# Layer normalisation of the SGU values ahead of the GLA output norm on VectorE

**Profile.** The page is one execution under the profiler, slowest core; times in us unless marked ns, Lnnn a source line. Parts: engine busy times, 40 slices in busy tenths (PEclk is TensorE's granted clock), DMA queues, the critical chain, the costliest instruction groups (busy, mean ns, idle before and its releaser), DMA issues. The chain is left out here.

```text
span 2798.0 us, 36961 instructions
## 1 busy us (share of the span) xinstructions
PE 2629.6 (94%) x13748; PEld 2374.3 (85%) x13748; DVE 1045.6 (37%) x1635; ACT 881.7 (32%) x1781; POOL 555.1 (20%) x642
## 2 busy tenths in 40 slices
PE   7999999659999699999999999999699999987998
PEld 5789999647777599999999999999588888876887
DVE  4200000257885454444343434443421243324332
ACT  4411111124443443333333333333322142214332
POOL 2100000135774311111111111110000012321222
PEclk9999999758999799999999999999899999998999
DMA  4311221424442411111111111111643476543221
GB/s 151 93 61 59 71 75 63 104 97 131 137 137 95 151 42 56 38 57 36 54 39 51 42 48 48 43 54 55 185 121 103 124 234 197 167 128 124 85 84 42
DMA packets 270523, 257.54 MB, mean 92 GB/s; under 512 B 15830, under 2 KB 232422, under 8 KB 270406
## 3 DMA queue, kind: packets, MB, share of 16 engines
q1 hardware_dynamic: 270444, 256.51, 29.8%
HBM read 179.20 MB, written 77.26 MB: 92 GB/s over the span
## 5 line engine op out<-in xcount | busy, mean ns | idle before, releaser
L1861 PE MATMUL up_acc<-xh,up_wh 128*128 128x416 f32 x1760 | 619.6, 352 | 0.0
L1861 PE MATMUL up_acc<-xl,up_wh 128*128 128x416 f32 x1760 | 616.5, 350 | 0.0
L1861 PE MATMUL up_acc<-xh,up_wl 128*128 128x416 f32 x1760 | 616.1, 350 | 0.0
L1788 DVE SCALAR_TENSOR_TENSOR up_conv<-up_up,ffn_features,up_conv 128x416 f32<-128x416 f32 (+1 forms) x440 | 284.1, 646 | 570.4 <-ACT up_conv L1705 558.2
L1861 PEld LDWEIGHTS up_acc<-xh,up_wl 128*128 128x128 f32 x1760 | 330.1, 188 | 4.2
L1861 PEld LDWEIGHTS up_acc<-xl,up_wh 128*128 128x128 f32 x1760 | 330.8, 188 | 2.8
L1861 PEld LDWEIGHTS up_acc<-xh,up_wh 128*128 128x128 f32 x1760 | 329.9, 187 | 2.9
L2165 PE MATMUL down_acc<-down_wh,down_sh 128*128 128x512 f32 x748 | 293.2, 392 | 24.1 <-DVE down_sl L2096 24.1
L1699 ACT ACTIVATE up_up<-up_acc 128x416 f32<-128x416 f32 (+1 forms) x220 | 113.2, 515 | 606.3 <-PE up_acc L1861 606.3
L2165 PE MATMUL down_acc<-down_wl,down_sh 128*128 128x512 f32 x748 | 292.4, 391 | 0.0
L2165 PE MATMUL down_acc<-down_wh,down_sl 128*128 128x512 f32 x748 | 292.4, 391 | 0.0
(11 more groups left out here) (271 smaller groups left out, 4248.2 us busy)
## 6 DMA issues: line engine op xcount, KB each, us to landing
down_raw<-hidden SPq DMA_DIRECT2D x34, 1408.0 KB, 7.6
hidden<-up_conv SPq DMA_DIRECT2D x110, 208.0 KB, 1.9
up_raw<-in_w_up SPq DMA_DIRECT2D x44, 512.0 KB, 3.9
proj_features<-in_outs SPq DMA_DIRECT2D x65, 208.0 KB, 1.9
down_ahead<-in_w_down SPq DMA_DIRECT2D x40, 256.0 KB, 5.4
in_raw<-in_w_in SPq DMA_DIRECT2D x19, 512.0 KB, 4.2
ple_x<-x SPq DMA_DIRECT2D x17, 512.0 KB, 4.2
in_x<-in_x_prompt SPq DMA_DIRECT2D x16, 512.0 KB, 3.6
```

What stands on the lines that cost most here:

```text
L1788: last = nc.vector.scalar_tensor_tensor(out=out, in0=x(c), in1=out, scalar=taps[:, at, c:c + 1].rearrange("p a c -> p (a c)"), op0=ALU.mul ...
L1861: last = nc.tensor.matmul(acc[b][:, 0:TB], w[kind][:, k, :], x[:, k, b * TB:(b + 1) * TB], start=(k == 0 and p == 0), stop=(k == KC - 1 an ...
```

**Starting point.**

| | before |
|---|---|
| median of 3 runs | 2799.3 us |
| profiled execution, its own time | 2799.69 us |
| profiled execution, span | 2798.0 us |
| TensorE busy, share of the span | 2629.6 us, 94% |
| VectorE busy | 1045.6 us, 37% |
| ScalarE busy | 881.7 us, 32% |
| GpSimd busy | 555.1 us, 20% |
| mean granted TensorE clock | 0.962 |

**Task.**

```python
q, k, v, r, glr, u, vs = jnp.split(h @ w_in, SPLIT_POINTS, axis=-1)
g = log_sigmoid(glr @ w_gla_gate + b_gla_gate) / 16
o, S_new = _gla(q, k, v, g, S0)                  # chunks of 64, state 64x128 a head
o = _rmsnorm(o, g_gla_out) * silu(r)
vn = layer_norm(gelu(vs), g_sgu_ln, b_sgu_ln)    # per token and group of 128
s_out = gelu(u) * (tril(w_spatial) @ vn + b_spatial)   # per 128 positions
x = x + _rmsnorm(concat(o, s_out) @ w_out, g_mix_post)
```

**Patch.**

`v_norm(t+1)` is called right after `log_decays(t+1)`, before the GLA norm of tile t-1, where it stood after `make_queries(t+1)`. `norm_gla` and `finish_gla`, which stood one behind the other, become one function.

```diff
-            def norm_gla(t):
+            def finish_gla(t):
                 s = t % 2
                 dve.wait_ge(inverse, t * 3 + 3)
                 for f in range(2):
                     nc.vector.tensor_tensor(mix_heads(s)[:, f], o_heads(f),
                                             inv[:, f, :].rearrange("p (q t) -> p q t", q=2), ALU.mult)\
                         .then_inc(gla_outs, 1)
-
-            def finish_gla(t):
-                s = t % 2
                 dve.wait_ge(b_in[s], t // 2 * 32 + 32)
...
                 if mixes(t + 1):
                     log_decays(t + 1)
+                    v_norm(t + 1)
                 if mixes(t - 1):
-                    norm_gla(t - 1)
                     finish_gla(t - 1)
                 if mixes(t + 1):
                     make_queries(t + 1)
-                    v_norm(t + 1)
```

**Outcome.** The kernel now needs 2.8% more time.

The changed kernel takes 2875.97 us, the median of four runs (2875.3 to 2876.09), against 2799.3 us for the kernel before. The ratio is 1.028, with a 95% interval of 1.027 to 1.029: slower by 76.7 us. The forecast was 2868 us, in a range of 2840 to 2886. The profiled execution took 2875.3 us, its span 2873.6.

A forecast was written before the change was run, and what follows sets the result against it. The prediction took TensorE to bound the steady mixing phase. Twelve tiles at 4.0 us of stall plus 1.9 of lower clock, less 2.0 for the first tiles and tile 4, gave +68.8 us: 2868 us, range 2840 to 2886.

The forecast's parts named there:

- What bounds the steady part, and the lead: Mixing phase, steady tiles: TensorE busy throughout, VectorE's GLA norm 0.71 us ahead of TensorE's L816, 0.65 of it usable.
- The wait for the power: VectorE ahead of the moved LN: it waits 0.6 us for GpSimd's power, where there was no wait.
- The LN beside L1147: VectorE's four LN instructions start together with GpSimd's residual add: 3.98 us instead of 1.10, bounds 1.10 and 4.5.
- TensorE's stall: TensorE ahead of L816: the norm starts 4.62 us later; less the lead of 0.65, a stall of 4.0 us a tile.
- The clock: TensorE behind each stall: work at a lower granted clock costs 1.9 us a tile, bounds 0 and 2.2.
- The rival "heavier": Steady tiles: clock fall twice as long, or gate meeting L1177 delays the split; 1.5 to 2 us more, 2890 us; 6 in 100.
- What comes back within the pass: Rest of a steady tile: the stall is not won back; an earlier GpSimd row mean gives at most 0.12 us.
- The first tiles: Tiles 1 and 2: the LN fits into VectorE's wait for the inverse norm, -1.0 us in all, bounds 0 and -2.
- Tile 4: Tile with the late DMA: it pays part of the price already and the DMA has more time, -1.0 us, bounds 0 and -2.
- The sum: Whole kernel: 12 x (4.0 + 1.9) = 70.8, less 2.0, is +68.8 us, giving 2868 us.
- The rival "VectorE gets through first": Steady tiles: the LN starts before L1147 and GpSimd waits; 1.1 us a tile, +11, 2811 us; 10 in 100.
- The rival "the stall without the clock": Steady tiles: TensorE stalls 4.0 us a tile but its clock stays up; +46, 2845 us; 14 in 100.

The follow-up runs named there:

- e5: The kernel before, with 15 unused matmuls a pass added on TensorE in passes 3 to 15: 2848.44 us against 2799.51.
- e1: The kernel before, with VectorE also waiting for GpSimd's power ahead of the GLA norm, the LN in its old place: 2801.78 us against 2798.62.
- e2: The changed kernel, with GpSimd held back ahead of its residual add (L1147) until the LN is through: 2810.98 us against 2798.62 for the kernel before.
- e8: The changed kernel, with GpSimd's residual add cut into four instructions: 2856.6 us against 2799.51 for the kernel before.
- e3: The changed kernel, with 15 unused matmuls a pass on TensorE inside the stall, passes 3 to 15: 2850.84 us against 2798.62 for the kernel before.
- e6: The changed kernel, with the LN ahead of the GLA norm in passes 0 to 2 only: 2796.35 us against 2799.51 for the kernel before.
- e9: The kernel before, with the LN between gate and queries and the sample state's two stores issued in pass 16: 2796.08 us against 2798.6.

**Why the prediction was right or wrong.**

- *What bounds the steady part, and the lead.* Held: TensorE alone (e5), with VectorE's norm at least 0.64 us ahead (e1).
- *The wait for the power.* Predicted 0.6 us, measured 0.57.
- *The LN beside L1147.* Predicted 3.98 us from start to start, measured 740.08 - 736.17 = 3.91. The single meeting in the earlier trace rows was the right row to price it by; e2 and e8 show the mechanism.
- *TensorE's stall.* Predicted 4.0 us a pass, measured 3.87 (e3 against the kernel before). 12 x 3.87 = 46.4 us.
- *The clock: this step missed, in its size.* Predicted 1.9 us a pass with an upper bound of 2.2; measured 2.71 in pass 7, and 31.2 us over the twelve (their 284.8 us less 12 x 21.13), 2.6 each. That the lower clock is the cause is shown by e3. The price was read from the work at the lower level in the earlier trace rows, 3.96 us at 0.57 and 4.38 us at 0.50. But the idle stretch of 4.66 us there has 0.73 itself: by an estimate from that number, some 2.5 us at the lower level fell where TensorE had no work to lose. In pass 6 of the changed kernel the idle stretch has 0.88, some 0.9 us by the same estimate, and the work behind it 0.50 over 5.95 us. So 2.2 was no upper bound.

  The lower bound of 0 rested on the idle stretch of 2.82 us at 898.75, with 1.00 behind it. The kernel before has a second one of the same length, with a fall behind it, which the prediction left out:

```profile
912.71:915.53 2.82, 0.00 (x1) 0.03 (x1) 0.90 (x2) 0.69 (x2) 0.93 (x3) 1.00 0.00 0
915.53:920.30 4.77, 4.77 (x14) 3.76 (x15) 0.52 (x1) 0.00 (x0) 2.37 (x1) 0.64 0.20 79
```

- *The rival "heavier"*, 6 in 100 and 2890 us: its first mechanism, a fall of the clock that lasts twice as long, is near what happened (5.95 us at the lower level, where 3.4 and 4.4 were counted). Its price of 1.5 to 2 us more a pass was too high; 0.7 more was measured. Its second mechanism, a late split, did not happen.
- *What comes back within the pass.* Nothing did. GpSimd's row mean now waits 9.09 us for ScalarE's squares, so it buys no time that GpSimd's gain and bias on the LN end earlier. The gate's meeting with GpSimd shrank (2.27 us, against 3.25), and the split shows 0.50 of idle time that nobody waits for.
- *The first tiles: this small term failed too.* Predicted -1.0; the first row scaling starts at 659.36 against 659.04, so nothing was gained. In pass 2 the LN did fit into the wait for the inverse norm, but the queue behind it did not get shorter: the two query products, 0.41 us each before, took 1.50 and 1.52 beside GpSimd's L1177 and L1179, and the split started at 653.19, where it had started at 651.70.
- *Tile 4.* Predicted -1.0. The wait for the DMA is gone from the trace after, as the longer pass 3 gives the load more time, and that is the 1.2 us by which pass 4 stood above 17.26.
- *The sum.* 12 x 3.87 + 31.2 - 1.2 = 76.4, which is what the passes 3 to 14 grew by in the two traces (284.8 less 208.4); how it splits into stall and clock rests on e3. The two profiled executions differ by 75.6, so -0.8 lies outside these passes. The forecast was 8 us low: the clock's term was 8.4 too small (12 x 0.7), the first tiles' gain of 1.0 was not there, and the stall's term was 1.6 too large (12 x 0.13).
- *The rival "VectorE gets through first"*, 2811 us: in the changed kernel L1147 was first in every one of the twelve passes, by 0.06 or 0.07 us, and no run made VectorE the first. e2 takes the meeting away in another manner, by holding GpSimd back, and its steady pass grew by 0.96 us where the rival had 1.1. Its median of 2810.98 has the 5.3 us of pass 4 in it, so it does not confirm the 2811.
- *The rival "the stall without the clock"*, 2845 us: e3 makes it, at 2850.84 with pass 15's matmuls in it (3.6 us), and so about 2847.

Open: what of e6's and e9's 3 us is real. The start of the steady part differs by up to 5.6 us between profiled executions of kernels with nearly the same first passes, and its cause was not looked into.

**What to carry to other kernels.**

Before moving work ahead of an instruction that the bounding engine waits for, find that instruction's lead, and price the moved work by how it runs at its new place and not at its old one: here four instructions of 1.1 us became 4.0, because they now started together with another engine's long one. Look in the trace for a place where the two already meet; one such pass out of twelve gave the price to 2%. And count a new stall of a TensorE-bound loop with the work done at the lower clock behind it: here 3.9 us of waiting brought 2.7 us more. When that price is read from another stall of the trace, read the clock inside the idle stretch too, and look at every stall of a like length: here two of 2.82 us told different things.

**What the runs showed of the hardware.**

- VectorE's LN (one SBUF tensor and two per-partition values in, SBUF out) and GpSimd's additions and products with SBUF inputs run one at a time, in turns. An LN instruction of 0.33 us takes 2.37 beside an addition of 2.35 us, and 0.76 beside one of 0.73. Cutting the addition into quarters made the LN take 2.79 us instead of 3.99. The Trainium skill, SBUF — State Buffer, "Who interferes with whom", says that whoever issues first gets the shared pair for the whole instruction, and 2.37 beside 2.35 us agrees. In e8 a row of GpSimd instructions let one of VectorE in after each.
- A stall of 3.79 us in a loop that otherwise keeps TensorE busy was followed by 5.95 us with a granted clock of 0.50 in nine passes and of 0.52 and 0.54 in two, and one of 3.80 us by 4.24 us at 0.60. One of 3.30 us (e2, pass 4) was followed by 5.98 us at 0.50. A stall of 2.59 us was followed by the lower clock as well, for shorter and longer stretches in turns (e8), one of 0.48 us by none (e2). Two idle stretches of 2.82 us in the kernel before were followed by 1.00 and by 0.64.
- Unused matmuls in a stall can pay: 15 of them a pass, 3.7 us, took 25 us off the changed kernel and added 49 to one without the stall.
